# A mixture-of-experts kernel in float32: throwaway matmuls, a new order of the last combines, and the final gain spread by TensorE

## The diff under test

Three edits, all around the last step. The gain is loaded as one row into one partition; in the last step, ahead of the downs, TensorE multiplies it by a row of ones into banks 4 to 7, ScalarE copies these four banks into `gain` with one instruction, and TensorE waits for that copy. Among the waits for the first four down chunks, TensorE issues 28 bf16 matmuls of 128x256 after the second chunk's wait and 28 after the third's, whose result nothing reads. The two combines of bank 2 stand ahead of `down(2, 3)`, where they stood behind it.

```diff
--- before.py
+++ after.py
@@ -291,6 +291,7 @@
     s_ost, s_oS, s_oN, s_oT, s_odt = (sem(n) for n in (
         "oT_sb_stored", "da_o_copied", "da_o_normed", "da_o_turned", "oT_da_stored"))
     s_ge, s_sig, s_gd = sem("gate_tile_copied"), sem("gates_squashed"), sem("gates_read")
+    s_gsp, s_gsc = sem("final_gain_spread"), sem("final_gain_copied")
     s_lam = sem("lambda_sums")
     s_lamE = sem("lambda_exps")
     s_At, s_Bt = sem("branch_a_read"), sem("branch_b_read")
@@ -539,11 +540,11 @@
         pool.dma_start(xr, x_rows).then_inc(s_xr, 16)
 
         pool.wait_ge(s_used, MRING + EXTRA + 1)
-        pool.dma_start(gain[:], fin_g.rearrange("(a d) -> a d", a=1).to_broadcast([P, D])).then_inc(s_gain, 16)
+        pool.dma_start(gain[0:1, :], fin_g.rearrange("(a d) -> a d", a=1)).then_inc(s_gain, 16)
 
 
         n_steps = pool.value_load(steps_i[0:1, 0:1], min_val=NQ, max_val=NQ * (T // SLOTS))
-        pool.wait_ge(s_gain, 32)
+        pool.wait_ge(s_gsc, 1)
         pool.wait_ge(s_add, n_steps * 8)
         for m in range(TB):
             pool.tensor_tensor(outS[:, m, 0:1024], acc[:, m, 0:1024], gain[:, 0:1024], ALU.mult).then_inc(s_xg, 1)
@@ -981,10 +982,22 @@
                         mm.then_inc(s_used, 1)
                 return mm
 
+            if final:
+                pe.wait_ge(s_gain, 32)
+                pe.wait_ge(s_ya, 2 * it + 1)
+                pe.wait_ge(s_yd, 2 * it + 1)
+                for n in range(4):
+                    mm = pe.matmul(ps[:, 4 + n, :], ones[0:1, :], gain[0:1, n * 512:(n + 1) * 512], start=True,
+                                   stop=True)
+                mm.then_inc(s_gsp, 1)
+                pe.wait_ge(s_gsc, 1)
+
             for c in range(2 if final else 4):
                 if c % 2 == 0:
                     for e in range(QUAD):
                         mlanded(pe, it, 16 + 2 * c + e)
+                        if final and e in (1, 2):
+                            keep_busy(KEEP_BUSY - 4)
                 for n in range(4):
                     mm = down(c, n)
                     if c == 3 and n < 3:
@@ -1002,11 +1015,15 @@
             for n in range(4):
                 mlanded(pe, it, 20 + n)
                 down(3, n)
+                if n == 2:
+                    combine(4)
+                    combine(5)
                 if n < 3:
                     pe.wait_ge(s_half[n + 1], 16)
                     down(2, n + 1)
-                combine(2 * n)
-                combine(2 * n + 1)
+                if n != 2:
+                    combine(2 * n)
+                    combine(2 * n + 1)
 
         step(0)
         pe.wait_ge(s_steps, 3)
@@ -1531,7 +1548,7 @@
         dve.wait_ge(s_fss, 1)
         link(dve.tensor_reduce(ss, cell[:, 42:48].rearrange("p (k m) -> p m k", m=TB), AX.X, ALU.add))
         rsqrt_dve(dve, link, rs, ss, 1.0 / D, H + 3)
-        dve.wait_ge(s_gain, 32)
+        dve.wait_ge(s_gsc, 1)
         for m, c0, width in ((0, 1024, 512), (0, 1536, 512), (1, 1024, 1024)):
             cols = slice(c0, c0 + width)
             dve.scalar_tensor_tensor(outS[:, m, cols], acc[:, m, cols], rs[:, m:m + 1], gain[:, cols], ALU.mult,
@@ -1784,6 +1801,8 @@
                 act.copy(yS[:, 1536:2048], ps[:, 7, :]).then_inc(s_ya, 1)
                 return
 
+            act.wait_ge(s_gsp, 1)
+            act.copy(gain[:], ps[:, 4:8, :].rearrange("p b n -> p (b n)")).then_inc(s_gsc, 1)
             act.wait_ge(s_used, it * QCH + (MRING + 22))
             act.copy(yS[:, 512:1024], ps[:, 5, :]).then_inc(s_ya, 1)
             act.preload_act_table_set(LN_EXP)
```

## What the kernel has to compute

```python
def rmsnorm(x, g):
    xf = x.astype(jnp.float32)
    y = xf * lax.rsqrt(jnp.mean(xf * xf, axis=-1, keepdims=True) + EPS)
    return (y * g.astype(jnp.float32)).astype(x.dtype)
...
    def expert_block(args):
        xblk, e = args
        return (jax.nn.silu(xblk @ w_gate[e]) * (xblk @ w_up[e])) @ w_down[e]
...
        h2 = rmsnorm(x, ffn_norm_g[l])
        x = x + hierarchical_moe(h2, w_group_router[l], w_expert_router[l], w_gate[l], w_up[l], w_down[l])
    return rmsnorm(x, final_norm_g)
```

## Baseline

| | |
|---|---|
| median of three runs | 1613.77 us (1612.65 to 1613.92) |
| the profiled execution | 1614.09 us, its span 1612.3 us |
| TensorE matmul busy | 1277.6 us, 79% of the span |
| TensorE weight load busy | 815.9 us, 51% |
| VectorE, ScalarE, GpSimd busy | 541.0, 417.2, 37.3 us |
| moved by DMA | 529.14 MB, mean 328 GB/s |
| chain that ended last, by engine | PE 58%, DMA 37%, DVE 2% |

### Its profile

How to read it: one execution, slowest core, us unless ns; L and a number is a source line. 1 busy time by engine, 2 the same in 40 slices (tenths; PEclk the granted TensorE clock), 3 DMA queues, 4 the chain that set the end, 5 groups by cost and what they waited for, 6 DMA issues and landing times.

```text
span 1612.3 us, 18573 instructions
## 1 busy us (share of the span) xinstructions
PE 1277.6 (79%) x7050; PEld 815.9 (51%) x7050; DVE 541.0 (34%) x1026; ACT 417.2 (26%) x799; POOL 37.3 (2%) x62
## 2 busy tenths in 40 slices
PE   9999999999999999999647647648657648558446
PEld 7888888877887888855114114114114115114111
DVE  5655568766767666430200200200200201101003
ACT  5544445656566555411000000000000000000001
POOL 2000001010000000000000000000000000000001
PEclk9999999999999999999878878879869878879877
DMA  9645545444434656799999999999999999999996
GB/s 337 252 174 202 208 166 199 157 156 156 147 136 150 246 187 226 301 414 430 431 432 429 430 432 432 430 432 432 430 432 432 430 431 430 431 431 432 430 429 264
DMA packets 77628, 529.14 MB, mean 328 GB/s; under 512 B 4656, under 2 KB 5376, under 8 KB 53904
## 3 DMA queue, kind: packets, MB, share of 16 engines
q1 hardware_dynamic: 76816, 524.88, 79.6%
q0 software_dynamic: 768, 3.65, 0.6%
HBM read 526.42 MB, written 2.10 MB: 328 GB/s over the span
## 4 chain that ended last, share of the span: by engine, by line
PE 58%; DMA 37%; DVE 2%; SPq 1%; issue 1%; ACT 1%; DVEq 0%; ACTq 0%
DMA arena<-in_w_up 21%; PE ps L574 13%; DMA arena<-in_w_down 12%; PE ps L576 12%; PE ps L575 12%; PE ps L933 9%; PE ps L973 5%; DMA arena<-in_w_gate 3%; SPq L479 1%; PE ps L868 1%; PE ps L880 1%; PE ps L564 0%; PE ps L842 0%; DVE split L1049 0%; PE ps L784 0%
## 5 line engine op out<-in xcount | busy, mean ns | idle before, releaser
L933 PE MATMUL ps<-arena,late 128*32 128x512 f32 x1776 | 274.1, 700 | 155.8 <-DMA arena<-in_w_up 155.3
L1049 DVE TENSOR_TENSOR split<-arena,split 128x512 fp32r<-128x512 f32 x448 | 307.1, 694 | 228.8 <-ACT split L1560 226.6
L574 PE MATMUL ps<-split 128*128 128x512 f32 x896 | 358.3, 400 | 2.9 <-ACT arena L1653 1.9
L576 PE MATMUL ps<-split 128*128 128x512 f32 x896 | 350.4, 391 | 0.0
L575 PE MATMUL ps<-split 128*128 128x512 f32 x896 | 349.9, 390 | 0.0
L1560 ACT CAST split<-arena 128x512 fp32r<-128x512 f32 x448 | 274.4, 622 | 270.8 <-PE ps L576 265.5
L933 PE MATMUL ps<-late 128*32 128x512 f32 x264 | 131.0, 669 | 92.3 <-DMA arena<-in_w_gate 92.3
L933 PEld LDWEIGHTS ps<-arena,late 128*32 128x32 f32 x1776 | 70.0, 126 | 263.3 <-issue 173.4
L574 PEld LDWEIGHTS ps<-split 128*128 128x128 f32 x896 | 168.8, 188 | 37.3 <-ACT arena L1653 2.4
L576 PEld LDWEIGHTS ps<-split 128*128 128x128 f32 x896 | 168.7, 188 | 36.6
L575 PEld LDWEIGHTS ps<-split 128*128 128x128 f32 x896 | 168.9, 188 | 32.1
(11 more groups left out here) (261 smaller groups left out, 628.1 us busy)
## 6 DMA issues: line engine op xcount, KB each, us to landing
arena<-in_w_up SPq DMA_DIRECT2D x61, 2048.0 KB, 19.8
arena<-in_w_down SPq DMA_DIRECT2D x52, 2048.0 KB, 23.3
arena<-in_w_gate SPq DMA_DIRECT2D x48, 2048.0 KB, 21.3
arena<-in_w_in SPq DMA_DIRECT2D x39, 2048.0 KB, 7.5
late<-in_w_gate SPq DMA_DIRECT2D x15, 2048.0 KB, 14.2
arena<-in_w_out SPq DMA_DIRECT2D x8, 2048.0 KB, 7.7
late<-in_w_down SPq DMA_DIRECT2D x8, 2048.0 KB, 15.1
arena<-in_w_branch_sb SPq DMA_DIRECT2D x4, 2048.0 KB, 7.8
```

Of the source, the lines that this page charges most:

```text
L574: pe.matmul(o, xH[:, kc, cols], wH[b], start=start, stop=False)
L576: mm = pe.matmul(o, xH[:, kc, cols], wL[b], start=False, stop=stop)
L933: mm = pe.matmul(ps[SLOTS * e:SLOTS * e + SLOTS, up, :], xgT[:, kc, SLOTS * e:SLOTS * e + SLOTS], expert_words(it, i, e, c), start=(kc == ...
L1049: dve.tensor_tensor(wL[b], piece_of_ring(c), wH[b].bitcast(F32), ALU.subtract).then_inc(s_wl, 1)
```

## Measured

The kernel needs nearly the same time, 0.24% more.

The changed kernel takes 1617.51 us (median of nine runs, 1615.82 to 1620.63), the kernel before 1613.77 us beside it (1612.38 to 1614.79). The ratio is 1.0024, 95% interval 1.0014 to 1.0035: slower by 3.7 us. The profiled execution of the changed kernel took 1616.36 us, its span is 1614.4 us; it is 1.15 us faster than the median.

The account below looks back on a forecast made before the run. Full DMA queues, with TensorE waiting for weights until 1574.64 us, were taken to bound the kernel, then TensorE, copies and adds. Terms -2.4 + 1.8 + 0.5 = -0.1 us gave 1613.6 us, range 1611.8 to 1616.8.

Parts of the forecast that it names:

- The smaller load: Removing the gain's 1.05 MB broadcast from the full DMA queues should land every weight behind it 2.4 us earlier.
- Full clock in the last downs: First 24 records of the last downs, 5.1 us at half clock, would take 2.6 at full clock: 2.5 us won.
- Spread and throwaways: Ahead of the downs: spread 3.5 us, ScalarE's copy 2.15, 56 throwaway matmuls 6.1; the downs start 4.3 us late.
- The way to the slower side: Clock falls in one-row matmuls and idle time: throwaways 2.6 us more; earlier weights don't carry through, 2.4 more: 1618.6 us.
- The new order: Bank 2's combines wait for VectorE's copy, so the last downs behind them come 0.86 us later; 0.5 us charged.

## Afterwards

### Why the prediction was wrong

The prediction said 1613.6 us, no change, in a range of 1611.8 to 1616.8 us. The kernel took 1617.51 us against 1613.77 before, slower by 0.24% (interval 0.14 to 0.35%).

**The main cause** is that the gain is spread ("the spread" below) by matmuls with one row, directly ahead of the throwaway matmuls, in the stretch before the last down weights. The one-row matmuls didn't hold TensorE's clock. With the same four matmuls over 128 rows, same columns and everything else as changed (the gain then comes out as sums of other numbers, so only the time is of use), the kernel took 1613.71 us, 3.7 us less by the ratios (1.0001 against 1.0024), and the granted clock stayed at 2.4 GHz throughout. With one row it fell to 1.2 GHz 2.2 us into them, the four took 5.09 us in place of 3.70, the 56 throwaways behind them 8.88 us in place of 6.29, and the downs began 27.47 us after the start of the last up projection's matmuls, the ones that wait for the last chunk of up weights, in place of 23.41 us. The kernel before needed 19.60 us. The times are medians over eleven and nine runs, the stages from one profile each. In the kernel with the smaller load and the spread alone the clock had fallen just ahead of the one-row matmuls; there they only failed to bring it back.

How this is tied to the Trainium skill: its page "TensorE: Matmul & The Clock Gate", section "What's actually happening", says that the default state is the slow one and that activity releases it. The traces agree where the throwaways ran, as the clock came back within 5.6 us of them. They show a limit too: one-row matmuls that filled TensorE's row of the timeline without a gap did not bring it back, in one profile for 7.19 us on end.

Point by point:

- **The smaller load, predicted -2.4 us: right within the noise.** With the one-row load as the only edit, and so without a gain on 127 of the partitions, the kernel took 1610.05 us, ratio 0.9980 [0.9971, 0.9989], 1.8 to 4.7 us less. The matmuls that wait for the last chunk of up weights began at 1552.38 us in the mean of the five profiles with the small load (1551.22 to 1553.26) and at 1554.79 us in the three with the broadcast (1553.70 to 1555.62): 2.40 us. The 3.82 us between the profiles of before and after are thus partly chance. The Trainium skill's page "Trainium Kernel Development and Optimization", section "Key Constraints", states that transfers issued from the queues of SyncE, ScalarE and GpSimd all run on the same 16 DMA engines; the trace agrees, as a megabyte less on GpSimd's queue moved the weights on SyncE's queue up.
- **Full clock in the last downs, predicted -2.5 us: right in size.** From the first down to the first combine took 9.61 us after and 12.09 us before. But the clock was not held up to there: it fell in the spread and came back in the throwaways, about 3.2 us before the downs.
- **Spread and throwaways, predicted to start the downs 4.3 us late: wrong, and the step that failed.** The sum charged 3.5 us for the spread's eight records and 6.1 us for the 56 throwaways, both at the full clock. The two stretches took 5.09 + 8.88 us, 4.4 us more, and the downs began 7.87 us late by stages. At full clock, with 128 rows, they took 3.70 and 6.29 us and the downs began 3.81 us late, so what failed is the clock and not the rest of the working. (The 3.5 was also a little low by its own source: combines of four records in 1.9 us make 3.8 us for eight.)
- **The way to the slower side, predicted 1618.6 us: its first half came.** It said that the one-row matmuls and the idle time behind them let the clock fall, with 2.6 us more for the throwaways: they took 2.59 us more than at full clock. It charged nothing for the one-row matmuls themselves, which took 1.39 us more. Its second half, that the earlier weights don't carry through, did not show: with the one-row load alone they did. The sum gave this way no part, and "slower" a chance of 0.09.
- **The new order, predicted +0.5 us: mis-sized.** The step was right where the clock held (4.61 against 4.06 us from the combines of one bank to those of the next). But alone in the kernel before it cost 2.3 us (1615.55 us, ratio 1.0014 [1.0005, 1.0023]): TensorE's idle time while it waits for VectorE's copy grew from 1.08 to 1.94 us, and in three profiles of five the clock fell in the matmuls behind it, which makes 6.26 us of the 4.06. Why in three and not in all five is not shown.
- **The throwaways by themselves are no loss.** In the kernel with the broadcast and without the spread they filled the wait for the last chunk, 6.29 us at full clock, ended 1.07 us before it landed, and made a kernel with the new order 3.4 us faster (ratio 0.9993 against 1.0014). Behind the spread, taking them away gained 3.7 us (1.0001 against 1.0024). The two edits compete for the same wait of 8.34 us: spread, copy and throwaways together took 11.87 us even with the clock held.

The first pieces add up: the smaller load with the spread (0.9985) and the order (1.0014) make 0.9999, where both together measured 1.0001. What stays open: the profiled execution shows 2.1 us of the loss, the median 3.7 us. Part of it is the last chunk of up weights, which came 3.82 us earlier from the one profile to the other and 2.40 us by the means over eight: with 2.40 the stages sum to 3.5 us (an estimate: -2.40 + 7.87 - 2.48 + 0.55). The runs of the changed kernel spread over 4.8 us (1615.82 to 1620.63), those of before over 2.4 us. Other profiles with the same pieces show where more can go, a spread of 7.19 us and combines with a fallen clock for 1.65 us more, but no trace of a slower execution of the changed kernel exists. The same page of the Trainium skill, in the same section, says that the number of slow matmuls at the start of one and the same kernel differs from run to run. The traces show something of the kind for a fall: the same one-row matmuls took 5.09, 4.08 and 7.19 us in three kernels that are alike up to there, as the clock fell 2.2 us and about 3.2 us into them and just ahead of them.

### What to carry to other kernels

Fill a wait of TensorE only as far as it reaches: count all that is put into it, at half clock as well as at full, and compare with the wait's end. Matmuls with one row do useful work, but here they did not keep the clock, so don't count on them for it. Where the clock matters behind them, full-row matmuls in their place kept it here; doing the spreading elsewhere was not tried. Moving work that waits for another engine's copy ahead of work that is ready turns a hidden wait into idle time, and here the idle time also put the clock at risk.

### What the hardware showed that I had not expected

One-row float32 matmuls, 128 columns of weights and 512 of data, showed TensorE busy without a gap, yet the clock fell 2.2 us into them in one kernel and stayed at 1.2 GHz for all 7.19 us of them in another. Why isn't shown. The same columns over 128 rows kept 2.4 GHz for 3.70 us in the same place, in the one profile of them, and the medians of the two kernels differ by 3.8 us. Also, an idle stretch of only 1.94 us, among short bursts of work, was followed by a fall of the clock in three of five profiles, while 1.08 us in the same place was not in any of three.
